# One list of steps over both layers of a hybrid decoder, with the layers' ends and beginnings interleaved

## The diff under test

Both layers' attention, FFN and openings are put in one list of steps, `flow`, and every engine walks it. In the last block of attention (the sampled tokens) and in the last output projection, six of FFN's first 44 up steps of pass 0 (`IN_TAIL`) are placed, in the order 0, 2, 4, 6, 1, 3: the first four read only the first half of the pass. Their results go to the first rows of `sb_XT` (`act_row`), which hold tokens that are no longer read, since the region of the activations is still in use. The norm of FFN's input is cut into smaller steps, with the modulation of its second half on GpSimd (before: ScalarE), and up weights are loaded from two blocks before the end. At the border of the layers the second layer's tile norms, first q/k/v heads and first gelu products are placed between the last eight down tiles. `w_in` is laid out in seven tiles of 256 columns (8 KB a partition, contiguous) and loaded as such; in the second layer its first five tiles are loaded as the last up weights' buffers come free. At the start the loads are in another order (x, zv, k and v, q, u) and `w_out` comes after the first block. The first tile of each layer computes u and the output projection for 4 token columns where it computed 128. The number of matmuls of the FFN does not change. The core of the diff:

```diff
--- before.py
+++ after.py
-    ("masks", [128, 6 * 128]), ("w_ada", [48 * 128, 8 * 256]), ("w_in", [2 * 128, 8 * 1792]), ("w_out", [2 * 128, 8 * 1024]),
+    ("masks", [128, 6 * 128]), ("w_ada", [48 * 128, 8 * 256]), ("w_in", [2 * 7 * 128, 8 * 256]), ("w_out", [2 * 128, 8 * 1024]),
...
-        self.lo = 128 if self.blks[0].kv_only else 0
+        self.lo = 252 if self.blks[0].kv_only else 0
...
+NWG, NWD, NCV = 5, 3, 3
+EARLY, NROW = (0, 2, 4, 6), 4
+FIRST = (0, 0, 2, 0, 2, 0, 2, 0)
+IN_TAIL = 6
...
-        steps += [("fq", None, q)] if f is not None else []
...
-    for p in range(4):
-        steps += [("wo", tiles[-1], p), ("xadd", tiles[-1], p)]
-    return tiles, blks, opening, steps
...
+        self.order = list(EARLY) + [v for v in range(2 * NF) if v not in EARLY] if p == 0 else list(range(2 * NF))
...
-    t0 = 255 if l == 0 else 384
+    t0 = 254 if l == 0 else 384
...
-    widths = [total // 6 + (1 if i < total % 6 else 0) for i in range(6)]
+    widths = [2 * (total // 12 + (1 if 2 * i < total % 12 else 0)) for i in range(6)]
...
+def flow(plans, passes):
+    steps = []
...
+    def act(A, v):
+        out, f = [("act", A, v)], v // 2
+        if v % 2:
+            if f + NWG < NF:
+                out += [("lup", A, f + NWG)]
+            elif not A.last:
+                out += [("lup", passes[A.l][A.p + 1], f + NWG - NF)]
+            elif A.l == 0:
+                out += [("lwin", 1, (f - NF + NWG + 1) % NWG)]
+            if f in (3, 5, 7):
+                out += [("ldn", A, (f - 3) // 2)]
+        return out
+
+    def opening_first():
+        tiles, blks = plans[0]
+        t0, t1 = tiles[0], tiles[1]
+        z, u = gelus(t1)[0:2], gelus(t1)[2:4]
+        m = modulate(t0)
+        out = [("latt", 0, 0), ("sq", t0, 0), ("nrm", t0, 0), ("pre", 0, 0)] + m[:4] + [("shift", 0, 0)] + m[4:] + [("sink", 0, 0)]
+        out += gelus(t0)[:1] + [("lnst", t0.full[0], 0)] + norm(t1) + heads_of(blks[0]) + z[:1] + [("lnr", t0, 0), ("xh", t0.full[0], 0)]
+        return out + heads_of(blks[1]) + [("lnst", t1.full[0], 0), ("tqk", blks[0], 0)] + gelus(t0)[1:] + z[1:] + u + [("lnst", t1.full[1], 0)]
+
+    def attention(l):
+        tiles, blks = plans[l]
+        front, out = passes[l][0], []
+        first_ups = list(front.order)
+
+        def up():
+            return [("up", front, first_ups[0])]
+
+        def taps():
+            v = first_ups.pop(0)
+            return [("cw", front, v)] + (act(front, front.order[front.at[v] - 1]) if front.at[v] else [])
+
+        pairs_left = list(range(NPRE, NLATE) if l == 0 else range(NLATE, 48))
...
+            out += [("sc", B, 0)] if attn else []
+            out += [("mix", unmixed, 0)] if unmixed else []
+            unmixed = None
+            if tail == 0:
+                out += up()
+            out += [("wo", before, p) for p in h1]
+            if tail == 1:
+                out += [("fn", front, 0), ("fr", front, 0)]
+            if tail == 0:
+                out += [("fn", front, 1)] + taps()
...
+            if tail == 1:
+                out += [("fs", front, (0, 0)), ("fs", front, (0, 1))]
+            if tail == 0:
+                out += [("fr", front, 1)] + up()
...
+            if tail == 2:
+                out += [("lup", front, f) for f in range(NWG)]
+            if l == 0 or i > 1:
+                out += ([("lwo", l, 0)] if i == 1 else []) + ada(0 if (l, i) == (0, 2) else 2 if l == 0 and i < 12 else 1, B)
...
+            if tail == 0:
+                out += [("fs", front, (1, 0)), ("fs", front, (1, 1))] + taps() + up() + [("ot", B, 0), ("fs", front, (1, 2)), ("fs", front, (1, 3)), ("close", front, 0)]
...
+            if tail == 1:
+                out += [("fs", front, (0, 2)), ("fs", front, (0, 3))]
+            if tail == 0:
+                out += taps() + up()
...
+            if tail == 1:
+                out += [("edge", front, 0), ("fq", front, 1)]
+            if tail == 0:
+                out += taps()
+        assert not pairs_left
+        for p in range(4):
+            if p % 2 == 0:
+                out += up()
+            out += [("wo", tiles[-1], p), ("xadd", tiles[-1], p)]
+            if p % 2 == 0:
+                out += taps()
+        return out
+
+    def ffn(l):
+        out = []
+        for A in passes[l]:
+            for i in range(IN_TAIL if A.p == 0 else 0, 2 * NF):
+                out += [("up", A, A.order[i]), ("cw", A, A.order[i])] + (act(A, A.order[i - 1]) if i > 0 else [])
+            out += act(A, 2 * NF - 1) + ([("cv", A, 0)] if A.last else [])
+            if not A.last:
+                nxt = passes[l][A.p + 1]
+                beside = {0: [("fq", nxt, 0)], 1: [("front", nxt, 0), ("fq", nxt, 1)], 2: [("fn", nxt, 0), ("fr", nxt, 0)],
+                          3: [("fn", nxt, 1)] + [("fs", nxt, (0, j)) for j in range(2)], 4: [("fs", nxt, (0, j)) for j in range(2, 4)] + [("fr", nxt, 1)],
+                          5: [("fs", nxt, (1, j)) for j in range(2)], 6: [("fs", nxt, (1, j)) for j in range(2, 4)] + [("close", nxt, 0)]}
+                down = {m: [("ldn", A, m + NWD)] for m in range(8 - NWD)}
+            elif l == 0:
+                tiles, blks = plans[1]
+                z, u = gelus(tiles[1])[0:2], gelus(tiles[1])[2:4]
+                m0, m1 = modulate(tiles[0]), modulate(tiles[1])
+                beside = {0: [("tab", 1, 0), ("sq", tiles[0], 0)], 1: [("nrm", tiles[0], 0)] + m0[:4], 2: m0[4:] + [("sq", tiles[1], 0)],
+                          3: [("nrm", tiles[1], 0)] + m1[:4] + heads_of(blks[0]), 4: m1[4:] + gelus(tiles[0])[:1],
+                          5: heads_of(blks[1]) + gelus(tiles[0])[1:], 6: [("lnst", B, 0) for B in tiles[0].full] + z[:1], 7: u + [("sq", tiles[2], 0)]}
+                down = {0: [("ldn", A, 3), ("lwin", 1, 5)], 1: [("ldn", A, 4)], 2: [("ldn", A, 5), ("lwin", 1, 6)], 3: [("ldn", A, 6)], 4: [("ldn", A, 7)]}
+            else:
+                beside, down = {}, {m: [("ldn", A, m + NWD)] for m in range(8 - NWD)}
+            for m in range(8):
+                out += beside.get(m, []) + [("dn", A, m)] + down.get(m, []) + ([("y", A, m)] if l == 1 else [])
+        return out
+
+    def opening_second():
+        tiles, blks = plans[1]
+        z, u = gelus(tiles[1])[0:2], gelus(tiles[1])[2:4]
+        out = [("tqk", blks[0], 0), ("latt", 1, 0), ("lwo", 1, 0), ("lnr", tiles[0], 0)] + [("xh", B, 0) for B in tiles[0].full]
+        return out + [("lnst", tiles[1].full[0], 0)] + z[1:2] + [("lnst", tiles[1].full[1], 0)]
+
+    steps += opening_first() + attention(0) + ffn(0) + opening_second() + attention(1) + ffn(1)
...
+        def early(f, B):
+            return B.s == 0 and f < NROW
+
+        def act_row(A, f, B):
+            if early(f, B):
+                return XT[:, 2 * f:2 * f + 2, 0:128].bitcast(BF16)[:, :, 0:B.OW // 2]
+            o = 390 * f if f < NROW else 390 * NROW + 780 * (f - NROW) + A.W0 * B.s
+            return cb.view(at_act + 2 * o, [B.OW], BF16)
...
-            def load_win(l, part):
-                c0, c1, S = ((1280, 1792, WINZ_IN), (768, 1280, WINU_IN), (0, 768, WINQ_IN))[part]
-                src = I["w_in"][l * 128:(l + 1) * 128, :].rearrange("p (k c) -> p k c", k=8)
-                e.dma_start(out=WIN[:, :, c0:c1], in_=src[:, :, c0:c1]).then_inc(*S.up(l, 16))
+            def load_win(l, s0, n, S):
+                r = (7 * l + s0) * 128
+                e.dma_start(out=WIN[:, s0:s0 + n, :, :], in_=I["w_in"][r:r + 128 * n, :].rearrange("(s p) (k c) -> p s k c", s=n, k=8)).then_inc(*S.up((l, s0), 16))
...
-            load_win(0, 0)
-            load_win(0, 1)
             load_x_on(e, 1)
-            load_win(0, 2)
+            load_win(0, 1, 2, WINZ_IN)
+            load_win(0, 0, 1, WINK_IN)
+            load_win(0, 3, 2, WINQ_IN)
+            load_win(0, 5, 2, WINU_IN)
...
-    shared["w_in"] = f(wi.reshape(2, 8, 128, 1792).transpose(0, 2, 1, 3).reshape(256, 8 * 1792))
+    wi = wi.reshape(2, 8, 128, 7, 256).transpose(0, 3, 2, 1, 4)[:, [2, 5, 6, 0, 1, 3, 4]]
+    shared["w_in"] = f(wi.reshape(2 * 7 * 128, 8 * 256))
```

More of the change, by code:

```diff
@@ L84, with layer_tiles @@
 NLATE = 36
-def layer_flow(l):
+NWG, NWD, NCV = 5, 3, 3
+EARLY, NROW = (0, 2, 4, 6), 4
+FIRST = (0, 0, 2, 0, 2, 0, 2, 0)
+IN_TAIL = 6
+def layer_tiles(l):
     cols = list(range(l, 20))
     tiles = [Tile(l, i, cols[2 * i:2 * i + 2]) for i in range(10)]
[L90 to L140, removed]
-        steps += [("fq", None, q)] if f is not None else []
[L142 to L190, removed]
-    for p in range(4):
-        steps += [("wo", tiles[-1], p), ("xadd", tiles[-1], p)]
-    return tiles, blks, opening, steps
@@ L196 @@
+    return tiles, [B for T in tiles for B in T.blks]
 class Sub:
@@ L212, in __init__ @@
         self.W0, self.W1 = widths
+        self.order = list(EARLY) + [v for v in range(2 * NF) if v not in EARLY] if p == 0 else list(range(2 * NF))
+        self.at = {v: i for i, v in enumerate(self.order)}
         first = 2 if p == 0 else 0
```

(37 more changed lines are left out.)

1359 lines of the change are left out of this document (701 added, 658 removed).

## The computation

```python
def _layer(x, c, pos, attend, conv_prev, p):
    b, t, _ = x.shape
    mod = jnp.dot(jax.nn.silu(c), p['w_ada']) + p['b_ada']
    sh_a, sc_a, g_a, sh_f, sc_f, g_f = [m[:, None, :] for m in jnp.split(mod, 6, axis=-1)]
    h = _rmsnorm(x, p['g_attn']) * (1 + sc_a) + sh_a
    q, k, v, zu, zv = jnp.split(h @ p['w_in'], IN_SPLITS, axis=-1)   # 512 | 128 | 128 | 512 | 512
    q = _rope(_rmsnorm(q.reshape(b, t, N_HEADS, HEAD_DIM), p['g_q']), pos)
    k = _rope(_rmsnorm(k.reshape(b, t, N_KV_HEADS, HEAD_DIM), p['g_k']), pos)
    v = v.reshape(b, t, N_KV_HEADS, HEAD_DIM)
    a_out = attend(q, k, v, p['sinks'])                # window of 128 keys, 8 heads on 2 kv heads, sinks
    u = jax.nn.gelu(zu)
    vg = _layernorm(jax.nn.gelu(zv).reshape(b, t, GMLP_GROUPS, GMLP_GW), p['ln_g'], p['ln_b'])
    vg = vg.reshape(b, t, GMLP_WIDTH)
    s_out = _spatial_gate(u, vg, p['w_s'], p['b_s'])   # causal 128x128 mix inside chunks of 128
    x = x + g_a * (jnp.concatenate([a_out, s_out], axis=-1) @ p['w_out'])
    h = _rmsnorm(x, p['g_ffn']) * (1 + sc_f) + sh_f
    hu = h @ p['w_ffn_in']                             # 1024 -> 2 * 2816
    ext = jnp.concatenate([conv_prev.astype(hu.dtype), hu], axis=1)
    conv = p['conv_b'] + sum(p['conv_w'][j] * ext[:, j:j + t] for j in range(CONV_W))   # width 3
    gate, up = jnp.split(conv, 2, axis=-1)
    x = x + g_f * ((jax.nn.silu(gate) * up) @ p['w_ffn_out'])
    return x, k, v, vg, ext[:, -(CONV_W - 1):]

def reference(x_prompt, x_sample, ...):                # (4, 4096, 1024) and (128, 8, 1024)
    for l in range(2):
        xp, kp, vp, _, cp = _layer(xp, c_prompt, pos_p, _swa_prompt, zero_conv, p)
        xs, ks_, vs_, gs_, cs_ = _layer(xs, c_sample, pos_s, attend_s, cache_conv[l], p)
    return (xp, xs, new_k_prompt, new_v_prompt, new_conv_prompt,
            new_k_sample, new_v_sample, new_gmlp_v_sample, new_conv_sample)
```

## Where the time went without the edit

| | |
|---|---|
| median of 3 runs | 1774.12 us (1773.23 to 1774.2) |
| profiled execution, its own time | 1774.99 us |
| span of the profiled (slowest) core | 1773.5 us; the eight cores 1760.8 to 1773.5 us |
| granted TensorE clock, mean over the span | 0.963 of full speed |
| TensorE matmul busy | 1588.8 us, 90% |
| VectorE / ScalarE / GpSimd busy | 1125.1 (63%) / 991.2 (56%) / 706.7 us (40%) |
| read from HBM | 301.47 MB |

### Profiler output for the unedited kernel

The page is one execution under the profiler, slowest core; times in us unless marked ns, Lnnn a source line. Parts: engine busy times, 40 slices in busy tenths (PEclk is TensorE's granted clock), DMA queues, the critical chain, the costliest instruction groups (busy, mean ns, idle before and its releaser), DMA issues.

```text
span 1773.5 us, 32587 instructions; the slowest of 8 cores (1760.8 to 1773.5 us)
## 1 busy us (share of the span) xinstructions
PE 1588.8 (90%) x11519; PEld 1010.6 (57%) x11572; DVE 1125.1 (63%) x2227; ACT 991.2 (56%) x1792; POOL 706.7 (40%) x954
## 2 busy tenths in 40 slices
PE   1578998859999999999988789987799999999998
PEld 1346666535555555555544566655566666656665
DVE  0256657549973897479723566674799369847972
ACT  2466767546662666267713667765466446626750
POOL 3266565614440443034402566654254134403430
PEclk9989999969999999999998899998899999999999
DMA  9965542337763676357395022106296568747836
GB/s 163 208 145 96 120 86 37 38 59 123 117 105 66 102 116 110 66 83 124 90 160 90 13 40 43 27 3 95 51 149 106 105 137 136 112 78 155 130 70 131
DMA packets 64077, 172.23 MB, mean 97 GB/s; under 512 B 12960, under 2 KB 28832, under 8 KB 63408
## 3 DMA queue, kind: packets, MB, share of 16 engines
q0 software_dynamic: 49040, 146.00, 50.8%
q1 hardware_dynamic: 14880, 24.14, 4.4%
HBM read 301.47 MB, written 11.49 MB: 176 GB/s over the span
## 4 chain that ended last, share of the span: by engine, by line
PE 81%; DVE 5%; DMA 5%; ACT 4%; issue 3%; POOL 1%; DVEq 0%; ACTq 0%; POOLq 0%; SPq 0%
PE ps_ring L465 27%; PE ps_qkv L465 19%; PE ps_pv L706 17%; PE ps_scores L465 13%; DMA sb_OV<-w_in 2%; DMA sb_OV<-w_ffn_out 1%; ACT sb_OV L811 1%; DVE sb_OV L1025 1%; DVE sb_OV L1106 1%; PE ps_scores L601 1%; PE ps_pv L465 1%; PE ps_pv L618 1%; DMA sb_OV<-w_ada 1%; DVE sb_OV L1058 1%; ACT sb_OV L847 1%
## 5 line engine op out<-in xcount | busy, mean ns | idle before, releaser
L465 PE MATMUL ps_ring<-sb_OV 128*128 128x256 bf16 (+5 forms) x3605 | 542.0, 309 | 50.3 <-DVE sb_XT L1070 17.4
L465 PEld LDWEIGHTS ps_ring<-sb_OV 128*128 128x128 bf16 x3624 | 352.8, 102 | 218.2 <-issue 72.6
L1302 POOL TENSOR_TENSOR sb_OV<-sb_OV 128x368 bf16<-128x368 f32 (+2 forms) x264 | 260.8, 988 | 538.8 <-ACT sb_OV L918 538.0
L465 PE MATMUL ps_qkv<-sb_OV 128*128 128x370 bf16 (+4 forms) x1982 | 348.0, 329 | 16.5 <-DVE sb_OV L1046 12.1
L706 PE MATMUL ps_pv<-sb_OV 128*128 128x368 bf16 (+2 forms) x2112 | 348.9, 328 | 14.7 <-DVE sb_XT L1146 7.7
L706 PEld LDWEIGHTS ps_pv<-sb_OV 128*128 128x128 bf16 x2112 | 208.3, 99 | 152.6 <-issue 23.7
L465 PEld LDWEIGHTS ps_qkv<-sb_OV 128*128 128x128 bf16 x2016 | 198.0, 99 | 152.2 <-issue 28.4
L465 PE MATMUL ps_scores<-sb_OV 128*128 128x370 bf16 (+2 forms) x1408 | 241.5, 324 | 0.0
L465 PEld LDWEIGHTS ps_scores<-sb_OV 128*128 128x128 bf16 x1408 | 137.4, 98 | 89.7
L913 ACT ACTIVATE sb_OV<-ps_scores,sb_small 128x368 f32<-128x368 f32 (+2 forms) x176 | 117.1, 666 | 109.7 <-PE ps_scores L465 109.7
L913 ACT ACTIVATE sb_OV<-ps_ring,sb_small 128x368 f32<-128x368 f32 (+2 forms) x176 | 117.0, 666 | 102.4 <-PE ps_ring L465 102.4
(11 more groups left out here) (133 smaller groups left out, 1688.8 us busy)
## 6 DMA issues: line engine op xcount, KB each, us to landing
sb_OV<-w_ffn_in POOLq DMA_DIRECT2D x132, 512.0 KB, 6.5
sb_OV<-w_ffn_out POOLq DMA_DIRECT2D x48, 704.0 KB, 8.8
sb_OV<-w_ada POOLq DMA_DIRECT2D x48, 512.0 KB, 9.1
sb_XT<-xT SPq DMA_DIRECT2D x7, 1024.0 KB, 8.8
yT<-sb_XT SPq DMA_DIRECT2D x2, 2944.0 KB, 11.6
sb_OV<-w_in POOLq DMA_DIRECT2D x4, 1024.0 KB, 28.2
sb_OV<-w_out POOLq DMA_DIRECT2D x2, 2048.0 KB, 36.4
sb_XT<-xT POOLq DMA_DIRECT2D x3, 1024.0 KB, 35.2
```

Of the source, the lines that this page charges most:

```text
L465: ins = e.matmul(out, a, b, start=i == 0, stop=i == len(pairs) - 1)
L1302: e.tensor_tensor(actT[:, f, o:o + B.OW], conv[0][i][:, 0:B.OW], conv[1][i][:, 0:B.OW], ALU.mult)._wait_ge(*ACT_SILU.at((A.n, v))).then_in ...
```

## Measured

Change in run time: -2.6%.

The changed kernel takes 1728.46 us (median of four runs) against 1774.16 us: ratio 0.974, 95% interval 0.972 to 0.9759, that is 45.7 us faster. In some runs the cores of one die have a lower clock and the time is longer (1938.37 us in one of these four, 1726.92 to 1728.67 us in the others); ratios and the medians of the experiments leave such runs out, so that experiment 2 stands with 1736.4 instead of 1742.12 us. The profiled execution has a span of 1725.4 us on its slowest core, 1711.8 to 1725.4 us over the eight.

The account below looks back on a forecast made before the run. TensorE was taken to bound the kernel, losing time at three borders and in the opening. Gains of 28 (attention ends), 10 (layer border) and 4 (opening) less 5 (chains) gave 37 us: 1774 - 37 = 1737 us, range 1716 to 1760 us.

Parts of the forecast that it names:

- Ends of attention: Both attention ends: six up steps (15.9 us) moved into each, 11 us landing in idle time; with clock, 28 us.
- Clock at the ends: Attention ends: full clock worth at most 8.5 and 8.8 us; 3 us taken at each, within the 28 us.
- Border of the layers: Between layers: load order removes 7.1 us w_ffn_out wait, heads among downs hide part of q/k norm's 5.9 us; 10 us.
- Between the passes: FFN: no term; the steady FFN was taken as busy without a gap at full clock, 605 matmuls in 100 us.
- Opening: Start of kernel: 4 us taken of the 10.0 us waited for w_in, with the narrowed first tiles.
- Longer chains: Mixed steps queue ahead of the sampled block's own work on ScalarE and VectorE: a loss of some 5 us.
- The forecast way to a slower kernel: Attention's last chain waits behind convolutions in in-order VectorE and ScalarE queues, 5 us more an end: about 1784 us; slower 0.07.

Follow-up runs that it names:

- experiment 2: Changed kernel with the second layer's first two q/k/v heads and its gelu products behind the last down tile, as before: 1736.4 us, ratio 0.9778.

## Review

### Why the prediction was right in its time and wrong in its terms

The time (1728.5 us) lies in the range that was given and near the 1737 us forecast, but that is in part luck: the ends of attention gave 15 us less than forecast, the border of the layers and the borders of the FFN's passes together 21 us more.

**What the change gained.** Of some 49 us between the profiled executions, medians over the cores, 19.4 us came at the border of the layers, 13.4 us at the two ends of attention, 11.7 us between the FFN's passes, 5.2 us in the opening and 2.2 us in the first layer's attention; the second layer's attention lost 3.3 us. The main cause is the order in which small steps of the other engines, and loads, stand in their queues, so that TensorE's next input is not behind them: putting back the old order at the border of the layers cost 15.1 us there, between the passes 10.3 us, and at the ends 9.2 and 9.9 us of idle time (this last run on another, slower chip). It is not the FFN work moved into attention.

**Ends of attention: 28 us forecast, by 15.9 us of up steps moved into idle time at each. This step failed.** The ends gave 13.4 us, and with all up steps back after attention the kernel took 1729.3 us (ratio to the original 0.9732, with them 0.974). The moved steps bring the seventh up step no more than 5.9 and 3.3 us forward (medians over the cores), since the attention chain beside them grew (from 19.7 to 28.6 us on core 4); then a new wait for up weights, of 3.7 to 4.9 us on the four slowest cores, and a step at half clock behind it (5.38 instead of 2.82 us) gave it back there. What did shorten the ends was the finer order of FFN's input norm: without early up steps TensorE idles 15.9 and 14.1 us there, against 22.1 and 20.4 us before, and with that order put back in the kernel without early up steps, TensorE's idle time rose by 9.2 and 9.9 us at the two ends, with waits of 6.3 us for the squares on ScalarE in front of the last scores and of up to 7.7 us for residual additions behind VectorE's scalings. The profile before had the first of these in it as a wait of 7.9 us for ScalarE, and the prediction filled the idle time instead of asking what had caused it.

**Clock at the ends: 3 us an end forecast.** What TensorE's busy time lost to the lowered clock (medians) fell from 8.0 to 6.3 us at the first end and from 8.4 to 6.5 us at the second, less than 2 us each. With the up steps back after attention it is 9.5 and 6.5 us. So the filled gaps did keep the clock up at the first end, for 3.2 us, but the idle time there is 1.2 us longer with them, so that the end was only 2.0 us shorter; at the second end they did nothing.

**Border of the layers: 10 us forecast, 19.4 us measured. The mechanism was right, the term half its size.** With the heads and gelu products behind the last down tile the stretch grew by 7.1 us and the q/k norm's waits of 6.2 us were back. With the loads of `w_in` back between those of `w_ffn_out` as well, it grew by another 7.9 us, with a wait of some 5 us for down weights. Together 15.1 of 19.4 us. The forecast counted idle time, and that fell by 10.5 us, as forecast. What it left out is the lowered clock behind each wait, 5.8 us before and 0.5 us after. Of the rest, 1.2 us is the narrowed first tile; the remainder was not taken apart.

**Between the passes: nothing forecast, 11.7 us measured. This step is missing.** The prediction read the FFN as gap-free from a window of 100 us in its middle. At the end of each pass VectorE scaled half of the next pass's input in one block of up to 8.8 us while finished down tiles waited in PSUM. With that order put back the kernel took 1738.1 us (ratio 0.9786), and the four borders grew by 10.3 us.

**Opening: 4 us forecast, out of the 10.0 us that TensorE waited for `w_in`; 5.2 us measured. The size was right, the reason was not.** The wait for `w_in` did not shrink (9.1 to 10.4 us before, 10.0 to 11.7 us after). The waits for the q/k norm, 5.9 to 6.2 us before, are gone: in the new order the first tiles' other products stand around the heads. Which of the reordered steps and loads carries it was not tried, nor was the seven-tile layout of `w_in` apart from its load order. The narrowed first tile was part of this term: the opening is 1.2 us longer without it, but the kernel is not slower (1726.5 us, ratio 0.9718).

**Longer chains: 5 us forecast, through steps queued ahead on ScalarE and VectorE.** They exist, and attention's last chain alone is 8.9 us longer on core 4. But 5.3 us of that arise on TensorE itself, whose first up step waits 2.90 us for its input and runs 5.39 us at half clock ahead of the block's second scores. The second layer's attention up to its end is 3.3 us longer too, with less idle time but 13.1 instead of 8.1 us lost to the clock. The forecast way to a slower kernel, in which the chains outweigh all, did not come about, since the up steps just broke even.

### What to carry to other kernels

Before idle time is filled with other work, ask which wait makes it and whether the waiting engine's releaser stands behind something that is not urgent; here the kernel with the norm's steps in their new order and nothing filled in had 6 us less idle time an end, and filling with 15.9 us of matmuls gave nothing. Work that is moved forward takes its operands forward too: look when its buffers are reloaded, and in which queue the load stands behind what, and count the step at half clock behind a new wait. A stage that is gap-free in its middle still has ends; window those apart, and cut a block on an engine that also empties PSUM into pieces shorter than the time in which TensorE fills the free banks. Read a gain on the slowest cores, not only in the median: here four cores gained from the moved steps and the four that set the time did not.

### What the runs showed of the hardware

A short wait of TensorE costs more than its length: the 3.68 us wait for up weights was followed by 16 matmuls in 5.38 us where the same step takes 2.82 us, so that it cost 6.2 us. That is close to the ratio of its two levels, 1.2 and 2.4 GHz, and the granted clock is 0.86 in the window from 400 to 425 us. The Trainium skill, "TensorE: Matmul & The Clock Gate", section "Part 1: The HAM clock gate", has the array at 1.2 GHz after it was idle and at 2.4 GHz once it is kept busy; the trace agrees. Matmuls over 4 columns took 29 ns each, against 117 ns for 128 columns at the lowered clock (16 in 1.87 us), yet taking 124 of 128 columns from 192 matmuls changed the time by nothing: two attentions with less work lost more to the clock (10.5 and 13.1 us instead of 8.8 and 10.5 us). One chip was slower by 2.3% on the kernel before (1813 to 1817 us against 1774 us) at a mean clock of 0.93 to 0.96 instead of 0.96 to 0.97: there the FFN's passes themselves, without a gap, ran below full clock (10.3 us lost between the first down tiles of the first and the last pass of layer one, in the kernel with the old order of the norm's steps at the ends, against none on the other chip).
